# Gated DeltaNet trunk on 8 cores: A's unit on GpSimd, decayed keys on ScalarE, an earlier w_out request, exponentials a half earlier

## The chip, the cores and the metric

The kernel runs as one launch on the 8 cores of one Trainium2 chip, all in float32 (TensorE also takes float32 rounded to fp32r). The time is that of the slowest core, in device microseconds, and a kernel's time is the median of several runs.

## The reference

One layer: a gated DeltaNet mixer and a SwiGLU feed-forward, each behind an RMSNorm, and a last RMSNorm, for 512 tokens of width 1024. Cut to what matters here:

```python
x = x + gdn_mixer(rmsnorm(x), w_in, conv_w, a_log, dt_bias, norm_w, w_out)
x = x + swiglu(rmsnorm(x), w_gate, w_up, w_down)
return rmsnorm(x)

# gdn_mixer: 8 key heads, 16 value heads, width 128
qkv = silu(causal_conv4(h @ w_in)); q, k = l2norm(q), l2norm(k)
L = strict_lower((beta * k) @ k.T * decay)          # in each chunk
u, w = solve(L + I, [beta * v, beta * k * exp(gc)]) # unit lower triangular
for chunk in chunks:                                # state S, 128 x 128 a head
    v_new = u - w @ S
    o = (q * exp(g)) @ S + (q @ k.T * decay) @ v_new
    k_dec = k * exp(g_last - g)                     # the decayed keys
    S = S * exp(g_last) + k_dec.T @ v_new
out = (rmsnorm(o) * silu(z)) @ w_out
```

## The kernel before

Each core owns 64 tokens and computes all 512 tokens of its window (those ahead of its own) for keys and values, in chunks of 128 tokens (NT = 4). The 16 value heads go in 8 groups of two, `a` = 0 and 1; a group has one key head. It is written per engine, each engine's program a list in fixed order with semaphores between them.

A group of `delta_rule(g)` has 8 halves, n = 0 to 7, half n for level n // 2 and value head n % 2. They invert I + N blockwise: the 16 x 16 diagonal blocks first, then levels 5, 6, 7 double the block. In a half TensorE multiplies `yr` by the masked `pmat` (L1000, L1007), ScalarE copies the result back to `yr` (L1375), and VectorE masks the next `pmat` (L1815). Behind the halves comes the window: TensorE transposes (L1018), ScalarE copies to `xmat` (L1404), TensorE computes the residual with A (L1032), VectorE makes `fmat` of it (L1835), TensorE refines (L1050), VectorE adds to `yfin` (L1847), and ScalarE puts the unit matrix into `yr` for the next group (L1312, `take_unit`).

Beside that three things of other groups run in the same lists:

- The state of group g - 1 goes through its four chunks. `HOP_AT` (L147) names the step of each hop: TensorE `z` (L932), ScalarE's copy to `zbuf` (L1346), TensorE `s` with the decayed keys `kdec` (L939), VectorE's `state` (L1758, L1760), TensorE `k` (L911), VectorE `rbuf` (L1747). Hop `k` of chunk 2 is at the start of half 4, that of chunk 3 at the start of half 6.
- TensorE fills in the projections of later groups (L758), 24 items of three matmuls a group, by `FILL` (L79). Their weights come in 128-column tiles over SP's queue; GpSimd splits each into a cast (`whi`, L714) and a remainder (`wlo`, L716), half a tile at a time: six units a group, in a ring of three. VectorE takes the sums out (`raw`, L1530) and convolves (L1576): values in halves 0 to 2, keys of group g + 2 in halves 5 to 7, behind ScalarE's first tap (L1298, half 4).
- A of later groups. GpSimd masks the decay arguments of group g + 2 (`mask_rows`, L531 to L537) behind its second unit, once the rows have come from DRAM. ScalarE takes the exponentials (`decay`, L1267, four of 128 x 128 for each head) in the halves of `DECAY_HALVES` (L149). In the window VectorE computes the column factors (L1590) and A = k k^T times factor times decay (`times_decay`, L1609). SP stores A to DRAM (`store_a`, L558) and loads its diagonal blocks; VectorE solves these in four parts in halves 3 to 6 (`solve`, L1642; products L1635, sums L1640). SP stores the solution (`store_solved`, L571) and loads it spread over partitions (`load_packed`, L576); VectorE multiplies it into `pmat` (`spread_solved`, L1695 to L1701), ahead of `fmat`. `unit_plus_n` (L1613, instruction L1618) adds the unit matrix to A, once A is stored: on VectorE in half 3 for group g + 1, before ScalarE's `take_a` (L1301) casts it in halves 6 and 7.

`decayed_keys` (L691, instruction L698) multiplies the keys `ktok` by a factor per token, on GpSimd, behind its sixth unit of the group and once the state of group g - 1 has read the old ones.

SP's queue is in order: for each group and tile u = 0, 1, 2 it asks for a weight tile, at u = 0 it waits for the solve, stores it, waits and loads the packed blocks, and then, in the first four groups, asks for one 2 MB tile of w_out (L641). At the end, once all weight tiles are used, it asks for the first three FFN tiles.

## Time and profile before

| | us |
|---|---|
| median of 3 runs (lowest, highest) | 517.08 (514.42, 521.11) |
| the profiled execution, its own time | 513.41 |
| its span, first to last instruction, slowest core (4) | 511.6 |
| spans of the eight cores | 493.1 to 511.6 |
| TensorE busy | 430.9 (84%) |
| VectorE busy | 300.5 (59%) |
| ScalarE busy | 241.7 (47%) |
| GpSimd busy | 144.1 (28%) |

Half 0 of group g starts on TensorE at 134.3, 180.2, 223.6, 267.5, 312.5, 356.4 and 397.5 us for g = 1 to 7; the groups end at about 427 us, and the rest is w_out and the FFN. In the rows PE is TensorE, PEld its weight load, DVE VectorE, ACT ScalarE, POOL GpSimd, SPq the queue of SyncE. A timeline line has start, duration, engine, line, operation, output <- inputs, shapes and count, and in brackets the idle time before it with what ended it. A merged line (x2, x4) spans several instructions. PEclk is the granted TensorE clock as a share of full speed. A wait for several semaphores is put down to the last one.

### The profile page before, as it was taken

The numbers are of one execution on the slowest core, as the hardware profiler recorded it, in microseconds if no ns is written. First come the engines' busy times: TensorE is split into PE (matmuls) and PEld (weight loads), VectorE is DVE, ScalarE is ACT, GpSimd is POOL, SyncE is SP. The second block draws the span as 40 slices with busy tenths as digits, with TensorE's granted clock in tenths as the row PEclk, the third lists the DMA queues.
The fourth block names the chain that finished last, engine by engine and source line by source line (L and its number), as shares of the span: only waits on it lengthen the run. The fifth ranks groups of instructions, "written<-read, shape, count | busy, mean of one in ns | idle before, by whom it ended". The sixth has DMA issues, their size and how long they took to land.

```text
span 511.6 us, 6910 instructions; the slowest of 8 cores (493.1 to 511.6 us)
## 1 busy us (share of the span) xinstructions
PE 430.9 (84%) x2439; PEld 310.7 (61%) x2439; DVE 300.5 (59%) x680; ACT 241.7 (47%) x604; POOL 144.1 (28%) x141
## 2 busy tenths in 40 slices
PE   2899886389887997897798889779994999899996
PEld 1567454267776886686587678658773667333432
DVE  2973693974777577588768758976773535200000
ACT  4434732058535755674674556458354544112111
POOL 2531131435435163244517315452110010000000
PEclk9999998879899898999999889999997899999999
DMA  8996896014510650461164024121008759999990
GB/s 210 333 326 171 192 269 214 6 42 163 182 42 6 212 155 36 158 188 43 17 235 133 1 52 131 41 50 45 6 6 268 250 180 315 374 295 337 330 388 21
DMA packets 36082, 82.16 MB, mean 161 GB/s; under 512 B 18064, under 2 KB 27216, under 8 KB 32592
## 3 DMA queue, kind: packets, MB, share of 16 engines
q1 hardware_dynamic: 36048, 81.72, 49.8%
q8 instruction: 20, 0.33, 0.3%
q14 instruction: 14, 0.11, 0.1%
HBM read 76.70 MB, written 5.01 MB: 160 GB/s over the span
## 4 chain that ended last, share of the span: by engine, by line
PE 47%; DVE 27%; DMA 15%; issue 5%; ACT 3%; POOL 1%; SPq 1%; DVEq 0%
PE bank L758 11%; PE bank L1146 8%; DMA packed<-solved 5%; PE bank L1007 4%; PE bank L1167 4%; DVE blk_t L1635 3%; PE bank L808 3%; PE bank L1000 3%; DVE pmat L1815 3%; DVE amat L1618 3%; DMA solved<-blk_x 3%; DVE amat L1609 3%; PE bank L911 3%; DMA wraw<-in_kv_tiles 2%; DVE va L1576 2%
## 5 line engine op out<-in xcount | busy, mean ns | idle before, releaser
L1375 ACT CAST yr<-bank 128x256 fp32r<-128x256 f32 (+1 forms) x128 | 54.9, 481 | 105.6 <-PE bank L1007 105.5
L758 PE MATMUL bank<-h_hi,wlo 128*128 128x512 f32 x192 | 87.0, 453 | 11.6 <-DVE wlo L1490 9.2
L758 PE MATMUL bank<-h_hi,whi 128*128 128x512 f32 x192 | 79.6, 414 | 0.0
L758 PE MATMUL bank<-h_lo,whi 128*128 128x512 f32 x192 | 78.8, 410 | 0.0
L714 POOL CAST whi<-wraw 128x512 fp32r<-128x512 f32 x47 | 34.3, 729 | 153.2 <-PE bank L758 132.0
L716 POOL TENSOR_TENSOR wlo<-wraw,whi 128x512 fp32r<-128x512 f32 x47 | 66.3, 1411 | 3.8
L1007 PE MATMUL bank<-yr,pmat 128*128 128x256 f32 (+1 forms) x256 | 44.9, 300 | 11.0 <-DVE pmat L1815 11.0
L758 PEld LDWEIGHTS bank<-h_hi,wlo 128*128 128x128 f32 x192 | 38.5, 200 | 18.9 <-issue 10.4
L1000 PE MATMUL bank<-pmat,yr 128*128 128x128 f32 x192 | 33.6, 300 | 18.5 <-DVE pmat L1815 15.2
L1000 PEld LDWEIGHTS bank<-pmat,yr 128*128 128x128 f32 x192 | 29.3, 204 | 31.1 <-DVE pmat L1815 20.8
L1007 PEld LDWEIGHTS bank<-yr,pmat 128*128 128x128 f32 x256 | 36.7, 204 | 14.9 <-DVE pmat L1815 14.1
L1576 DVE SCALAR_TENSOR_TENSOR va<-raw,cols,va 128x512 f32<-128x512 f32 x48 | 41.3, 914 | 7.1 <-ACT va L1289 7.1
L758 PEld LDWEIGHTS bank<-h_hi,whi 128*128 128x128 f32 x192 | 38.3, 199 | 9.2
L758 PEld LDWEIGHTS bank<-h_lo,whi 128*128 128x128 f32 x192 | 38.9, 202 | 4.2 <-issue 0.2
L698 POOL TENSOR_TENSOR kdec<-ktok,cd 128x512 f32<-128x512 f32 x16 | 19.9, 1263 | 48.8 <-PE bank L939 48.8
L1701 DVE TENSOR_TENSOR pmat<-packed,cst 128x512 fp32r<-128x512 f32 x16 | 10.8, 714 | 37.7 <-DMA packed<-solved 37.7
L1815 DVE TENSOR_TENSOR pmat<-bank,cst 128x512 fp32r<-128x512 f32 x48 | 32.3, 677 | 0.0
L1747 DVE SCALAR_TENSOR_TENSOR rbuf<-bank,gates,vn 128x128 f32<-128x128 f32 x48 | 14.6, 346 | 29.6 <-PE bank L911 17.8
L1907 DVE TENSOR_TENSOR acts<-bank,sg 128x256 f32<-128x256 f32 (+1 forms) x6 | 2.4, 402 | 44.5 <-ACT sg L1461 44.5
L1146 PE MATMUL bank<-big,h 128*64 128x512 f32 x64 | 28.3, 595 | 0.0
L911 PE MATMUL bank<-state,kf 128*128 128x256 f32 x42 | 14.3, 422 | 15.8 <-DVE state L1760 15.8
L1576 DVE SCALAR_TENSOR_TENSOR kf<-raw,cols,kf 128x512 f32<-128x512 f32 x24 | 23.4, 976 | 4.9 <-ACT kf L1298 4.4
(222 smaller groups left out, 823.4 us busy)
## 6 DMA issues: line engine op xcount, KB each, us to landing
big<-in_wide_tiles SPq DMA_DIRECT2D x6, 2048.0 KB, 15.7
wraw<-in_kv_tiles SPq DMA_DIRECT2D x23, 512.0 KB, 5.7
late<-in_ffn_tiles SPq DMA_DIRECT2D x5, 2048.0 KB, 16.1
big<-in_out_tiles SPq DMA_DIRECT2D x4, 2048.0 KB, 10.4
big<-in_ffn_tiles SPq DMA_DIRECT2D x4, 2048.0 KB, 10.5
dcmat<-decay_rows SPq DMA_DIRECT2D x8, 512.0 KB, 4.5
unsolved<-amat SPq DMA_DIRECT2D x8, 512.0 KB, 5.3
last<-in_ffn_tiles SPq DMA_DIRECT2D x2, 2048.0 KB, 13.2
```

The lines of the kernel that those rows point to most:

```text
L698: nc.gpsimd.tensor_tensor(kdec[:, a, :, :], ktok[g % 2][:, :, :], per_token(cd[:, g, a, :]), ALU.mult).then_inc(kdec_done, 1)
L714: nc.gpsimd.tensor_copy(whi[slot][:, :, :], wraw[n % RAW_RING][:, ks, :]).then_inc(hi_ready, 1)
L716: nc.gpsimd.tensor_tensor(wlo[n % RAW_RING][:, ks, :], wraw[n % RAW_RING][:, ks, :], whi[slot][:, :, :].bitcast(F32), ALU.subtract).then_i ...
L758: mm = nc.tensor.matmul(bank[stream_bank(st)][:, :], w, r[:, k, :], start=(k == 0 and j == 0), stop=(k == KD - 1 and j == 2))
L911: mm = nc.tensor.matmul(chain_in, kf[g % KF_RING][:, t, :], state[:, :, :].rearrange("p a i -> p (a i)"), start=True, stop=True)
L1000: mm = nc.tensor.matmul(b4[a][:, t, :], yr[:, a, t, 1, :], pmat[:, a, t, :], start=True, stop=True)
L1007: mm = nc.tensor.matmul(dst, pmat[:, a, t, :], src, start=True, stop=True)
L1146: mm = nc.tensor.matmul(bank[c % 3][j * OWN:(j + 1) * OWN, 0:width], h2[:, k % HALF, k // HALF, :], slot[:, k, cols], start=(n == 0), stop ...
L1167: mm = nc.tensor.matmul(bank[Y_BANK][hf * OWN:(hf + 1) * OWN, :], acts[:, k0 + k, :], by_rows(slot)[:, k, hf * COLS:(hf + 1) * COLS], star ...
L1375: op = nc.scalar.copy(yr[:, a, 2 * hf:2 * hf + 2, 0:parts, :], pair[:, :, 0:parts, :])
L1576: nc.vector.scalar_tensor_tensor(out=acc, in0=src, scalar=cw[:, g, 1 + tile, j:j + 1], in1=acc, op0=ALU.mult, op1=ALU.add).then_inc(done i ...
L1815: nc.vector.tensor_tensor(pmat[:, a, :, :], b4[a][:, :, :], over_tiles(LEVEL0 + i - 1), ALU.mult).then_inc(pm_done, 1)
```

## The change

- `unit_plus_n` takes an engine as an argument, and stands beside `mask_rows`. For group 0 it is still on VectorE; for the others GpSimd does it, behind its fourth unit of the group (part 3).
- `decayed_keys` moves from GpSimd to ScalarE: for each of the two heads four activations of 128 x 128 with a scale per token, in halves 6 and 7, behind the copy to `yr` and ahead of `take_a`.
- The exponentials of group g + 2 are in halves 2 and 3 instead of 3 and 4.
- SP asks for the tile of w_out ahead of `store_solved` and `load_packed`.
- `spread_solved` stands behind `fmat` instead of ahead of it.

```diff
--- before.py
+++ after.py
@@ -146,10 +146,9 @@
 
 HOP_AT = {("z", 0): "mid0", ("s", 0): "half1", ("k", 1): "start2", ("z", 1): "mid2", ("s", 1): "half3", ("k", 2): "start4",
           ("z", 2): "mid4", ("s", 2): "half5", ("k", 3): "start6", ("z", 3): "mid6", ("o", 3): "half7"}
-DECAY_HALVES = (3, 4)
+DECAY_HALVES = (2, 3)
 DECAY_TILES = 2
 V_TAPS = (0, 1, 2)
-UNIT_HALF = 3
 K_FIRST_TAP = 4
 K_TAPS = (5, 6, 7)
 SOLVE_PARTS = (3, 4, 5, 6)
@@ -536,6 +535,13 @@
             for a in range(2):
                 ops.tensor_tensor(dcmat[:, a, :, :], dcmat[:, a, :, :], over_tiles(UNSEEN), ALU.add).then_inc(arg_done, 1)
 
+        def unit_plus_n(engine, ops, g):
+
+            engine.wait_ge(unsolved_out, 16 * (g + 1))
+            for a in range(2):
+                engine.wait_ge(a_chain, g * 2 + a + 1)
+                ops.tensor_tensor(amat[g % 2][:, a, :, :], amat[g % 2][:, a, :, :], over_tiles(IDENT), ALU.add).then_inc(a_done, 1)
+
         block = ctx.enter_context(nc.Block())
 
         @block.sync
@@ -632,13 +638,13 @@
                         store_a(g + 2)
                     if n < len(KV_ORDER):
                         load_kv_tile(n)
-                    if u == 0:
-                        store_solved(g + 1)
-                        load_packed(g + 1)
                     if u == 0 and g < NZ:
                         s = (g + 2) % SLOTS
                         sp.wait_ge(big_used, g + 3)
                         sp.dma_start(flat_cols(big[s]), out_tiles[g * P:(g + 1) * P, :]).then_inc(big_in[s], 16)
+                    if u == 0:
+                        store_solved(g + 1)
+                        load_packed(g + 1)
                 if g + 2 < GROUPS:
                     load_blocks(g + 2)
                 if g == 1:
@@ -688,19 +694,6 @@
             pool.wait_ge(blocks_zeroed, 1)
             nc.gpsimd.memset(blk_x[:, 0:BASE * BASE:BASE + 1], 1.0).then_inc(blocks_zeroed, 1)
 
-            def decayed_keys(g):
-
-                pool.wait_ge(ktok_copied, g + 1)
-                pool.wait_ge(c_chain, g * 3 + 3)
-                if g > 0:
-                    pool.wait_ge(sn_done, g * 3)
-                for a in range(2):
-                    nc.gpsimd.tensor_tensor(kdec[:, a, :, :], ktok[g % 2][:, :, :], per_token(cd[:, g, a, :]),
-                                            ALU.mult).then_inc(kdec_done, 1)
-
-
-
-
             for m in range(1, GROUPS * UNITS_GROUP):
                 n, hf, slot = m // 2, m % 2, m % RING
                 ks = slice(HALF * hf, HALF * (hf + 1))
@@ -720,10 +713,8 @@
                     mask_rows(pool, nc.gpsimd, 1)
                 elif g >= 0 and part == 1 and g + 2 < GROUPS:
                     mask_rows(pool, nc.gpsimd, g + 2)
-                elif g >= 0 and part == UNITS_GROUP - 1:
-                    decayed_keys(g)
-            for g in range(GROUPS - 2, GROUPS):
-                decayed_keys(g)
+                if g >= 0 and part == 3:
+                    unit_plus_n(pool, nc.gpsimd, g + 1)
 
         @block.tensor
         def _(pe):
@@ -1305,6 +1296,16 @@
                     act.wait_ge(yr_done, (g - 1) * HALVES + 4 + a + 1)
                 nc.scalar.copy(yr[:, a, :, 1, :], amat[g % 2][:, a, :, :]).then_inc(ar_done, 1)
 
+            def decayed_keys(g, a):
+
+                act.wait_ge(ktok_copied, g + 1)
+                act.wait_ge(c_chain, g * 3 + 3)
+                if g > 0:
+                    act.wait_ge(sn_done, g * 3)
+                for t in range(NT):
+                    op = nc.scalar.activation(kdec[:, a, t, :], ktok[g % 2][:, t, :], ACT.Copy, scale=cd[:, g, a, t:t + 1])
+                op.then_inc(kdec_done, 1)
+
             def take_unit(g, a):
 
                 if g > 0:
@@ -1392,8 +1393,10 @@
                         nc.scalar.activation(sz[:, :, :], sz[:, :, :], ACT.Silu).then_inc(sz_done, 1)
                         act.wait_ge(qconv_done, GROUPS)
                         nc.scalar.activation(qs[:, :, :], qacc[:, :, :], ACT.Silu).then_inc(qs_done, 1)
-                    if n >= HALVES - 2 and not is_last:
-                        take_a(g + 1, a)
+                    if n >= HALVES - 2:
+                        decayed_keys(g, a)
+                        if not is_last:
+                            take_a(g + 1, a)
                 if g + 2 < GROUPS:
                     silu_k(g + 2)
                 if g == 0:
@@ -1609,13 +1612,6 @@
                         op = nc.vector.scalar_tensor_tensor(out=amat[g % 2][:, a, t, :], in0=b4[4][:, t, :], scalar=cc[:, g, a, t:t + 1],
                                                             in1=dcmat[:, a, t, :], op0=ALU.mult, op1=ALU.mult)
                     op.then_inc(a_chain, 1)
-
-            def unit_plus_n(g):
-
-                for a in range(2):
-                    dve.wait_ge(a_chain, g * 2 + a + 1)
-                    dve.wait_ge(unsolved_out, 16 * (g + 1))
-                    nc.vector.tensor_tensor(amat[g % 2][:, a, :, :], amat[g % 2][:, a, :, :], over_tiles(IDENT), ALU.add).then_inc(a_done, 1)
 
             def keep_own_decay(g, a):
 
@@ -1729,7 +1725,7 @@
             evac_kv(0, 1)
             for j in range(CONV - 1, -1, -1):
                 convolve_k(1, j)
-            unit_plus_n(0)
+            unit_plus_n(dve, nc.vector, 0)
             evac_kv(0, 2)
             for part in range(4):
                 solve(0, part)
@@ -1797,8 +1793,6 @@
 
                 def beside_level(n):
 
-                    if n == UNIT_HALF and g + 1 < GROUPS:
-                        unit_plus_n(g + 1)
                     if n in V_TAPS:
                         for a in range(2):
                             convolve_v(g, a, CONV - 2 - V_TAPS.index(n))
@@ -1822,8 +1816,6 @@
 
                 evac_with(f"mid{HALVES - 1}")
                 evac_with("window0")
-                if not is_last:
-                    spread_solved(g + 1)
                 if is_last:
                     dve.wait_ge(last_kk_done, 1)
                     dve.wait_ge(c_chain, g * 3 + 3)
@@ -1835,6 +1827,8 @@
                     nc.vector.scalar_tensor_tensor(out=fmat[:, a, :, :], in0=b4[2 + a][:, :, :], scalar=-1.0, in1=over_tiles(IDENT),
                                                    op0=ALU.mult, op1=ALU.add).then_inc(f_done, 1)
                 evac_with("window2")
+                if not is_last:
+                    spread_solved(g + 1)
                 if g + 2 < GROUPS:
                     column_factors(g + 2)
                     times_decay(g + 2)
```

## Rows read from the trace of the kernel before

**Rows 1.** the page, the chain that ended last, shares of the span by engine

```profile
PE 47%; DVE 27%; DMA 15%; issue 5%; ACT 3%; POOL 1%; SPq 1%; DVEq 0%
```

**Rows 2.** waits, whole kernel: who waited for whom, us in total, times, longest

```profile
DVE pmat L1701 <- DMA packed<-solved: 37.7, 8, 9.9
...
DVE fmat L1835 <- PE bank L1032: 16.0, 9, 4.4
```

**Rows 3.** timeline, VectorE, group 3 behind half 3: start, us, instruction [idle before]

```profile
235.68 1.86 DVE L1618 TENSOR_TENSOR amat<-amat,cst 128x512 f32<-128x512 f32 x2
...
238.37 0.68 DVE L1815 TENSOR_TENSOR pmat<-bank,cst 128x512 fp32r<-128x512 f32 x1
```

**Rows 4.** timeline, TensorE, ahead of L911 in half 4 of groups 1, 2, 6

```profile
151.28 0.70 PE L911 MATMUL bank<-state,kf 128*128 128x256 f32 x2 [2.21 <-DVE state L1760]
...
196.17 0.99 PE L911 MATMUL bank<-state,kf 128*128 128x256 f32 x2 [2.36 <-DVE state L1760]
...
370.74 0.70 PE L911 MATMUL bank<-state,kf 128*128 128x256 f32 x2 [1.09 <-DVE state L1760]
```

**Rows 5.** timeline of half 4 to 6 of group 1: ScalarE, VectorE, TensorE

```profile
155.93 1.28 ACT L1274 ACTIVATE dcmat<-dcmat,gates 128x128 f32<-128x128 f32 x4
...
157.85 1.06 DVE L1576 SCALAR_TENSOR_TENSOR kf<-raw,cols,kf 128x512 f32<-128x512 f32 x1 [1.76 <-ACT kf L1298]
...
160.08 0.70 PE L911 MATMUL bank<-state,kf 128*128 128x256 f32 x2 [1.03 <-DVE state L1760]
```

**Rows 6.** timeline of the window of group 2, engines in turn

```profile
217.92 0.69 DVE L1835 SCALAR_TENSOR_TENSOR fmat<-bank,cst 128x512 fp32r<-128x512 f32 x1 [0.20 <-PE bank L1032]
...
218.64 0.61 POOL L714 CAST whi<-wraw 128x512 fp32r<-128x512 f32 x1 [7.82 <-PE bank L758]
...
219.33 1.29 POOL L716 TENSOR_TENSOR wlo<-wraw,whi 128x512 fp32r<-128x512 f32 x1
...
222.03 1.28 DVE L1847 TENSOR_TENSOR yfin<-bank,yr 128x512 f32<-128x512 f32 x2
...
223.57 0.63 PE L1000 MATMUL bank<-pmat,yr 128*128 128x128 f32 x4 [0.38 <-DVE yfin L1847]
```

**Rows 7.** timelines where VectorE and GpSimd work together, and where VectorE is alone

```profile
62.46 2.51 POOL L537 TENSOR_TENSOR dcmat<-dcmat,cst 128x512 f32<-128x512 f32 x2
...
63.87 1.13 DVE L1635 TENSOR_TENSOR blk_t<-blk_a,blk_x 64x16 f32<-64x16 f32 x1
...
143.99 1.40 DVE L1576 SCALAR_TENSOR_TENSOR va<-raw,cols,va 128x512 f32<-128x512 f32 x2
...
231.71 2.85 DVE L1576 SCALAR_TENSOR_TENSOR va<-raw,cols,va 128x512 f32<-128x512 f32 x2
...
126.11 1.71 DVE L1701 TENSOR_TENSOR pmat<-packed,cst 128x512 fp32r<-128x512 f32 x2 [6.60 <-DMA packed<-solved]
```

**Rows 8.** timelines of the window of group 6: VectorE, TensorE

```profile
391.48 1.29 DVE L1701 TENSOR_TENSOR pmat<-packed,cst 128x512 fp32r<-128x512 f32 x2 [9.95 <-DMA packed<-solved]
...
393.43 1.97 PE L1050 MATMUL bank<-yr,fmat 128*128 128x128 f32 x8 [7.00 <-DVE fmat L1835]
```

**Rows 9.** timelines of ScalarE: half 7 and window, groups 2 and 7

```profile
211.05 0.65 ACT L1375 CAST yr<-bank 128x256 fp32r<-128x256 f32 x2 [1.89 <-PE bank L1007]
...
219.79 2.17 ACT L1415 ACTIVATE vn<-bank,nk 128x128 f32<-128x128 f32 x8 [0.67 <-PE bank L1041]
...
421.38 1.07 ACT L1404 COPY xmat<-bank 128x512 f32<-128x512 f32 x2 [0.53 <-PE bank L1018]
```

**Rows 10.** time to landing: L579 (min/median/max), then w_out (page)

```profile
DMA to landing us min/median/max: 2.3/3.4/9.1
...
big<-in_out_tiles SPq DMA_DIRECT2D x4, 2048.0 KB, 10.4
```

**Rows 11.** windows of group 2, half 4: busy us of each engine

```profile
core 4: us, PE busy (x) PEld busy (x) DVE busy (x) ACT busy (x) POOL busy (x), PEclk, DMA share, GB/s
...
196.20:199.60 3.40, 3.40 (x13) 3.06 (x14) 2.40 (x12) 0.65 (x2) 0.00 (x0) 0.54 0.00 0
```

## The prediction

> **What bounds the kernel now.** I read the page first. The chain that ended last is 47% TensorE, 27% VectorE and 15% DMA [rows 1]: no engine is full, two of them hand the work to each other. So the next view is the list of waits. The longest wait of VectorE inside the eight groups is the one for the solved blocks, 37.7 us in 8 waits; the other large one, 16.0 us in 9, is for the residual products of L1032 ahead of fmat [rows 2]. Both come ahead of fmat, one after the other, so either hides the other: this must be settled group by group in the timelines. Then I read the stretches around L1618. In group 3 VectorE does the two unit additions (1.86 us), then until 238.37 the first part of the solve (0.9 us), then the mask of half 4 [rows 3], and TensorE idles until the state that follows that mask. TensorE's idle ahead of L911 in half 4 is 2.21 us in group 1, 2.36 in group 2, 1.37 to 1.39 in groups 3 to 5, 1.09 in group 6 [rows 4]: here VectorE is the bound. In half 6 it idles again, 1.03 us in group 1; there VectorE had waited 1.76 us for kf's first tap, which ScalarE does after 1.28 us of exponentials [rows 5]. The last place is the window behind the halves. In group 2 fmat ends at 218.6, column factors and amat follow, yfin starts at 222.03, ScalarE takes the unit, TensorE starts the next group at 223.57 after 0.38 us idle [rows 6]. So VectorE sets the end of the window too, by the work behind fmat.
>
> **The unit of A moves to GpSimd.** 14 additions leave VectorE's loop, two a group: 2.38, 2.38, 2.83, 1.86, 1.86, 1.86 and 1.28 us in groups 0 to 6 (group 3's is in [rows 3]). If nothing else changed, the idle of [rows 4] would go, 9.8 us in groups 1 to 6. GpSimd does them after its fourth unit. Nothing behind them on its queue is late: its next weight tile is used only in the group's second half. Two additions of this shape took it 2.51 us [rows 7]. The price is what they do to VectorE's instructions that read two SBUF tensors. While GpSimd added (62.46 to 64.97), the solve's first product, 0.17 us when alone, took 1.13 [rows 7]; the whole first part of the solve then took 2.1 us for 0.9. Two convolutions took 1.40 us alone and 2.85 beside GpSimd [rows 7]. Behind GpSimd's fourth unit come, in groups 2 to 5, just this first part of the solve (price 0 to 1.9, one GpSimd addition and a cast; I take 1.1, the nearest row), and in groups 1 and 6, where GpSimd is earlier, the two convolutions of half 2 (0 to 2.4; I take 1.4). Gains: group 1 1.0; group 2 1.7; groups 3 to 5 0.7 each; group 6 -0.1; together 4.7 us. The Trainium skill, page "SBUF — State Buffer", section "SBUF: two separate sides", says that such an instruction and a GpSimd one hold a common port pair by turns, each for its whole length. The row 1.13, ending with GpSimd's addition, agrees with it, and by it alone the price would lie at the upper ends and the gain be near nothing.
>
> **Exponentials a half earlier.** ScalarE does the 1.28 us in half 2 and 3 instead of 3 and 4; it idles before its next copy in both. In half 4 kf's first tap comes 1.28 us earlier. VectorE waited for it in groups 1, 2 and 4 (1.76, 1.47, 0.99 us), but TensorE can use only its own idle in half 6, 1.03, 1.05 and 0.87 (the first in [rows 5]); in groups 3 and 5 there was next to no wait, 0.1 each. Together 3.1 us. The rows of dcmat are masked by then: the mask of GpSimd ends at least two us before half 2.
>
> **spread_solved moves behind fmat.** Its 1.2 us lay under the wait for L1032 in groups 1 to 5 and cost nothing; behind fmat it is in front of column factors, amat and yfin, all on the path of [rows 6]. Worse, GpSimd casts the next tile at 218.64, 0.1 us after fmat, and subtracts at 219.3: spread, which reads packed and a table from SBUF, meets both. Bounds: 1.2 alone, 3.1 if it waits for a cast (0.61) and a subtraction (1.29). The nearest row is the same instruction beside the same cast in group 0, 1.71 for two [rows 7]. I take 1.7: five windows, 8.5 us lost. TensorE then idles 0.4 + 1.7 = 2.1 us there.
>
> **Group 0** comes out at nothing: the unit's 2.38 and the late blocks (fmat 2 us late) are given back by GpSimd's additions beside the query convolutions, and by ScalarE, which has no idle there in halves 6 and 7 and now gets the decayed keys. **Group 6** gains. Its blocks land late, 9.95 us of wait, since three FFN tiles are asked for right behind them, and fmat sits behind spread: TensorE idles 7.00 us for it [rows 8]. With fmat first, the refinement runs while the blocks travel; spread still ends at 392.7, and yfin can follow at once, 1.9 us earlier.
>
> **Decayed keys to ScalarE.** Eight activations with a column took 2.17 us (vn) [rows 9], so 1.07 for each of the two times four. ScalarE had 1.89 us idle before the copy of half 7 in group 2, and behind it takes over some of the idle ahead of xmat. In group 7 that idle is 0.53 [rows 9]: xmat is 0.5 us late, of which L1032 feels 0.2. What GpSimd saves there is not on the path. Bounds: 0 and 1.07 in each of eight groups; I take 0.2 in all.
>
> **w_out asked for earlier.** A tile takes 10.4 us to land, the packed blocks 2.3 to 9.1 [rows 10]. Asked for at the group's start, w_out lands before the solve ends, and the blocks no longer share with it. SP waits for nothing new, its semaphore was passed before group 0. But the blocks are needed 2 to 4 us later than they land anyway, so this is worth nothing beyond group 0. The next weight tile has over 10 us to spare.
>
> **The clock.** After 2.36 us idle the granted clock was 0.54 for 3.4 us [rows 11]. Three idles of this size shrink (groups 1, 2 and 4), five of 2.1 us appear. The bounds are two such falls fewer and five more; at 0.8 us of lost projections I put one fall more on the path, +0.8.
>
> **Sum**, from the profiled execution, 513.41 us (span 511.6): -4.7 - 3.1 + 8.5 - 1.9 + 0.2 + 0.8 = -0.2, so 513.2 us. The median of the runs shown is 517.08, 1.007 of the profiled one; the same share gives 516.9.
>
> **Rivals.** (a) *VectorE is really freed*: GpSimd's additions meet nothing. For it: halves of the two-input instructions fall into GpSimd's gaps; against it, every row where both were busy. Then -9.8 (all idle of rows 4), -4.5 (half 6; freed also in groups 3 and 5, 0.7 each), spread 1.3 a window +6.5, group 0 -1.0, group 6 -1.9, ScalarE +0.2: -10.5, 502.9, or 506.5 against the median. Chance 0.23. (b) *The port decides*: every two-input instruction behind GpSimd's waits for a whole one. For it the 1.13 and 2.85; against it 1.71 where the two merely alternated. Its place is the window, 3.1 us for spread in each of five (+7.0 on my sum), and behind half 3 it takes the relief of 4.7: -0.2 + 11.7 = +11.5, 524.9, or 528.7. It decides once spread costs over 3 us and L1618's relief is gone. This side is slower than before. Chance 0.18. (c) *The change doesn't do what it says*: w_out was never in the way, or the blocks stay late for another reason. The waits of groups 1 and 2, 1.3 us with w_out behind, speak for it. With fmat ahead this costs only group 0's share, some 0.5 us, 517.4; it lies within my case.
>
> **How the numbers follow.** My case, no change, with chance 0.59 has its own range 509 to 523 (spread 1.2 to 2.3 a window, relief 2 to 8 us). The range that should hold 8 of 10 reaches to the others' middles: 504 to 527. A change of 2%, 10.3 us, is about what a measurement of this kernel can tell from none. Rival (a) lies at that line, so its chance is faster's; (b) is slower's: faster 0.23, within 0.59, slower 0.18.
>
> **What would show it.** Right: L1618 on GpSimd at about 2.5 us for two; the first solve product over 0.9 us in groups 2 to 5; idle ahead of L911 in half 4 below 1 us; no wait for kf's first tap; L1701 directly behind L1835 at 1.7 us a pair; TensorE's idle before half 0 near 2 us; group 6 without 7 us ahead of L1050. Wrong: spread at 1.3 and the solve unslowed (then a), or spread near 3 and L911 as late as before (then b); or an idle of ScalarE ahead of its copies gone, so that the decayed keys are on the path.

## The result, and the profile after

The changed kernel takes 527.61 us (median of 4 runs, 526.5 to 529.8) against 515.75 (4 runs, 512.9 to 521.1): 1.026 times as long, interval 1.020 to 1.032. It is slower, and above the predicted range. Some executions are slower because the cores of one die are granted a lower clock; the ratios here leave them out, so a ratio need not be the quotient of the two medians beside it. The profiled execution took 527.97 us (span 526.2, core 1), where the one before took 513.41. In what follows, L749 is the projections (before L758), L902 hop k (L911), L991 and L998 a half's products (L1000, L1007), L1009 the transposes (L1018), L1023 the residual (L1032), L1631 and L1636 the solve (L1635, L1640), L1697 spread, L1827 fmat, L1841 yfin, L543 the unit, L707 and L709 GpSimd's cast and subtraction.

To find where the time went I cut each core's TensorE timeline at two marks: the first product of half 0 and the first transpose behind half 7. From the one to the other are a group's "halves", from there to the next half 0 its "window". Medians over the eight cores, in us:

```
                    g0    g1    g2    g3    g4    g5    g6    g7   sum
halves before     35.0  33.9  35.1  33.5  34.1  32.9  25.8  22.9  253.2
halves after      34.9  33.5  32.4  31.8  32.2  32.9  30.4  22.9  251.0
window before     11.4  10.5  11.5  11.1  10.8  11.2   9.5         76.0
window after      15.5  13.4  13.4  13.2  14.0  14.2   8.3         92.0
```

The halves gained 2.2 us and the windows lost 16.0; 13.8 in all, beside 14.6 between the two profiled executions. So the loss stands in the windows, and in group 6's halves.

The window of group 2 after, VectorE and then GpSimd and TensorE, answers to [rows 6] (columns as there):

```profile
219.05 0.69 DVE L1827 SCALAR_TENSOR_TENSOR fmat<-bank,cst 128x512 fp32r<-128x512 f32 x1 [0.20 <-PE bank L1023]
219.65 1.70 DVE L1697 TENSOR_TENSOR pmat<-packed,cst 128x512 fp32r<-128x512 f32 x2
221.27 1.24 DVE L1596 TENSOR_SCALAR s<-ksum 128x4 f32<-128x4 f32 x1
...
225.69 1.28 DVE L1841 TENSOR_TENSOR yfin<-bank,yr 128x512 f32<-128x512 f32 x2
...
219.77 1.03 POOL L707 CAST whi<-wraw 128x512 fp32r<-128x512 f32 x1 [9.40 <-PE bank L749]
220.88 1.61 POOL L709 TENSOR_TENSOR wlo<-wraw,whi 128x512 fp32r<-128x512 f32 x1
...
225.82 0.33 PE L951 MATMUL bank<-cst,of 128*128 128x128 f32 x1 [1.58 <-DVE of L1774]
227.23 0.63 PE L991 MATMUL bank<-pmat,yr 128*128 128x128 f32 x4 [1.07 <-DVE yfin L1841]
...
228.48 0.63 PE L749 MATMUL bank<-h_lo,whi 128*128 128x512 f32 x1
```

The spread costs the 1.70 us I had taken. But the next instruction, the first column factor, of 128 x 4 elements, takes 1.24 us; it ends at 222.51, where GpSimd's subtraction ends (222.49). In the kernel before it ran between fmat and GpSimd's cast, and took 0.16:

```profile
218.52 0.16 DVE L1593 TENSOR_SCALAR s<-ksum 128x4 f32<-128x4 f32 x1
```

So it is in all the windows of groups 1 to 5 on all eight cores: the factor takes 1.24 or 1.25 us after, and before it took 0.16 in 39 of the 40. That is 1.1 us a window over my sum. Yfin starts 5.95 us behind fmat's end, where it was 3.42: 2.5 us more. TensorE idles 1.58 + 1.07 = 2.65 us where it idled 0.38 [rows 6], and behind it a projection product takes 0.63 us instead of 0.39.

By the rule of the Trainium skill ("SBUF — State Buffer", section "SBUF: two separate sides") GpSimd and a VectorE instruction with two SBUF inputs, or one in a two-port mode, which a tensor_scalar like this factor can enter, lock a shared pair of ports: whichever starts first has it for its whole instruction. The two equal ends agree with it; that the factor was in such a mode is shown by no row.

The first 12 us of a group, windows view, before (core 4) and after (core 1):

```profile
core 4: us, PE busy (x) PEld busy (x) DVE busy (x) ACT busy (x) POOL busy (x), PEclk, DMA share, GB/s
223.60:235.60 12.00, 10.68 (x66) 9.25 (x66) 9.73 (x15) 5.71 (x12) 9.19 (x9) 1.00 0.49 142
```

```profile
227.20:239.20 12.00, 11.91 (x62) 10.19 (x62) 7.20 (x13) 6.12 (x14) 8.57 (x9) 0.86 0.44 131
...
368.90:380.90 12.00, 12.00 (x56) 10.62 (x57) 5.83 (x12) 4.96 (x11) 3.21 (x4) 0.74 0.07 7
```

The granted clock falls from 1.00 to 0.86 behind the longer idle, and in group 6, behind 3.69 us of idle, to 0.74. TensorE is busy for nearly all of the stretch and gets fewer instructions done (62 for 66). The mean over all cores is 1.00 before in each of groups 2 to 6, and 0.79 to 0.89 after.

Half 4 of group 3 answers to [rows 3, 4]; VectorE, GpSimd, TensorE, after:

```profile
240.91 0.59 DVE L1647 TENSOR_SCALAR blk_x<-blk_a 64x8 f32<-64x8 f32 x1
...
241.93 0.98 DVE L1631 TENSOR_TENSOR blk_t<-blk_a,blk_x 64x24 f32<-64x24 f32 x1
...
243.04 0.68 DVE L1809 TENSOR_TENSOR pmat<-bank,cst 128x512 fp32r<-128x512 f32 x1
...
237.50 3.41 POOL L543 TENSOR_TENSOR amat<-amat,cst 128x512 f32<-128x512 f32 x2
...
241.55 1.31 POOL L709 TENSOR_TENSOR wlo<-wraw,whi 128x512 fp32r<-128x512 f32 x1
...
244.28 0.70 PE L902 MATMUL bank<-state,kf 128*128 128x256 f32 x2 [0.82 <-DVE state L1756]
```

The solve's first part takes 2.1 us, the length I had forecast, and the idle ahead of hop k is 0.82 for 1.37. But the collision is not the one I had priced. The additions end (240.91) as this part starts, and its first product is free. Caught are its scaling (L1647), 0.59 us for 0.16, until the end of GpSimd's cast (241.47), and its second product, 0.98 for 0.18, until the end of the subtraction. In groups 2 to 5 of all cores this part takes 2.2 us from its first start to its last end in 28 of 32 cases and 3.4 in the other four; before it took 0.98 in all. The median idle ahead of hop k there is 0.82 for 2.33; the core of [rows 4] had smaller idles than most.

In group 6 the two convolutions of half 2 are caught whole; on ScalarE the decayed keys now stand ahead of the copy to xmat:

```profile
379.93 3.14 DVE L1579 SCALAR_TENSOR_TENSOR va<-raw,cols,va 128x512 f32<-128x512 f32 x2
...
379.53 2.98 POOL L543 TENSOR_TENSOR amat<-amat,cst 128x512 f32<-128x512 f32 x2
...
399.72 1.28 ACT L1306 ACTIVATE kdec<-ktok,cd 128x128 f32<-128x128 f32 x4
...
401.41 1.06 ACT L1407 COPY xmat<-bank 128x512 f32<-128x512 f32 x2
...
402.05 2.05 PE L1023 MATMUL bank<-xmat,amat 128*128 128x128 f32 x16 [1.51 <-ACT xmat L1407]
...
407.45 1.29 DVE L1697 TENSOR_TENSOR pmat<-packed,cst 128x512 fp32r<-128x512 f32 x2 [2.62 <-DMA packed<-solved]
```

TensorE waits 1.51 us for xmat, where it waited 0.24 before. The wait for group 6's packed blocks is 2.62 us, for 9.95 in [rows 8]; the refinement L1041 runs before it, as forecast.

### The profile page after: what moved, and what is told of

Same layout as the page of the kernel before. It is cut to its first block, busy times and chain, and to the rows that moved or that the text cites. A ratio compares the mean times of both kernels' runs of the same rounds, so it can differ in the third digit from the quotient of the medians.

```text
span 526.2 us, 6958 instructions; the slowest of 8 cores (505.0 to 526.2 us)
## 1 busy us (share of the span) xinstructions
PE 441.0 (84%) x2439; PEld 318.1 (60%) x2439; DVE 303.7 (58%) x666; ACT 260.3 (49%) x668; POOL 147.7 (28%) x139
## 4 chain that ended last, share of the span: by engine, by line
PE 51%; DVE 30%; DMA 10%; issue 5%; ACT 3%; SPq 1%; DVEq 0%; ACTq 0%
PE bank L749 14%; PE bank L1137 7%; DVE blk_t L1631 5%; PE bank L998 4%; PE bank L1158 4%; PE bank L991 3%; DVE va L1579 3%; PE bank L799 3%; DVE pmat L1809 3%; DVE amat L1612 3%; PE bank L1023 2%; PE bank L902 2%; DVE pmat L1697 2%; DVE qacc L1712 2%; DMA packed<-solved 2%
## 5 line engine op out<-in xcount | busy, mean ns | idle before, releaser
L749 PE MATMUL bank<-h_hi,wlo 128*128 128x512 f32 x192 | 89.8, 468 | 9.4 <-DVE wlo L1493 8.8
L749 PE MATMUL bank<-h_hi,whi 128*128 128x512 f32 x192 | 81.9, 427 | 0.0
L749 PE MATMUL bank<-h_lo,whi 128*128 128x512 f32 x192 | 81.8, 426 | 0.0
L707 POOL CAST whi<-wraw 128x512 fp32r<-128x512 f32 x47 | 35.6, 758 | 151.3 <-PE bank L749 129.8
L709 POOL TENSOR_TENSOR wlo<-wraw,whi 128x512 fp32r<-128x512 f32 x47 | 69.3, 1474 | 3.8
L991 PE MATMUL bank<-pmat,yr 128*128 128x128 f32 x192 | 35.6, 313 | 29.1 <-DVE pmat L1809 20.7
L991 PEld LDWEIGHTS bank<-pmat,yr 128*128 128x128 f32 x192 | 31.2, 217 | 42.0 <-DVE pmat L1809 26.7
L998 PE MATMUL bank<-yr,pmat 128*128 128x256 f32 (+1 forms) x256 | 46.0, 306 | 12.0 <-DVE pmat L1809 12.0
L749 PEld LDWEIGHTS bank<-h_hi,wlo 128*128 128x128 f32 x192 | 40.4, 210 | 16.4 <-issue 9.9
L998 PEld LDWEIGHTS bank<-yr,pmat 128*128 128x128 f32 x256 | 37.5, 208 | 16.3 <-DVE pmat L1809 15.4
L749 PEld LDWEIGHTS bank<-h_hi,whi 128*128 128x128 f32 x192 | 40.0, 208 | 9.8
L749 PEld LDWEIGHTS bank<-h_lo,whi 128*128 128x128 f32 x192 | 40.5, 211 | 4.7 <-issue 0.2
L1827 DVE SCALAR_TENSOR_TENSOR fmat<-bank,cst 128x512 fp32r<-128x512 f32 x16 | 11.1, 691 | 43.3 <-PE bank L1023 43.3
L1743 DVE SCALAR_TENSOR_TENSOR rbuf<-bank,gates,vn 128x128 f32<-128x128 f32 x48 | 14.6, 346 | 35.0 <-PE bank L902 22.7
L1137 PE MATMUL bank<-late,h 128*64 128x512 f32 (+1 forms) x96 | 24.9, 524 | 0.0
L533 POOL COPY qhat<-dcmat 128x128 f32<-128x128 f32 x7 | 2.7, 386 | 78.7 <-DMA dcmat<-decay_rows 78.7
## 6 DMA issues: line engine op xcount, KB each, us to landing
last<-in_ffn_tiles SPq DMA_DIRECT2D x2, 2048.0 KB, 13.2
```

The costliest lines, as they stand in the source:

```text
L707: nc.gpsimd.tensor_copy(whi[slot][:, :, :], wraw[n % RAW_RING][:, ks, :]).then_inc(hi_ready, 1)
L709: nc.gpsimd.tensor_tensor(wlo[n % RAW_RING][:, ks, :], wraw[n % RAW_RING][:, ks, :], whi[slot][:, :, :].bitcast(F32), ALU.subtract).then_i ...
L749: mm = nc.tensor.matmul(bank[stream_bank(st)][:, :], w, r[:, k, :], start=(k == 0 and j == 0), stop=(k == KD - 1 and j == 2))
L991: mm = nc.tensor.matmul(b4[a][:, t, :], yr[:, a, t, 1, :], pmat[:, a, t, :], start=True, stop=True)
L998: mm = nc.tensor.matmul(dst, pmat[:, a, t, :], src, start=True, stop=True)
L1137: mm = nc.tensor.matmul(bank[c % 3][j * OWN:(j + 1) * OWN, 0:width], h2[:, k % HALF, k // HALF, :], slot[:, k, cols], start=(n == 0), stop ...
```

## The experiments

Most kernels change one thing, runs 8 and 11 several; ratios are to the kernel before, measured on the same chip; windows and halves are medians over the cores of one profiled execution. The first four share one chip (before: 514.2 us), the next four another (514.9), the last three a third (513.9).

**1. The spread back ahead of fmat**, the other four edits kept.

```diff
                 evac_with("window0")
+                if not is_last:
+                    spread_solved(g + 1)
...
                 evac_with("window2")
-                if not is_last:
-                    spread_solved(g + 1)
```

> The changed kernel with spread_solved back ahead of fmat, all else changed. Theory W (the windows: spread behind fmat puts 1.7 us for itself and 1.1 us for a column factor caught beside GpSimd's subtraction on the path, 2.9 us in each of five windows, and the longer idle of TensorE makes its granted clock fall at the start of every group, 0.86 instead of 1.00): windows of groups 1 to 5 back at 10.5 to 11.5 us, the clock of the first 12 us of a group back at 1.00, about 14 us gone, 0.985 to 1.000 of before. Rival U (GpSimd's additions beside VectorE's two-input instructions, and the decayed keys on ScalarE, carry the loss): still 1.015 or more.

Measured: 512.04 us, 0.997 (0.993 to 1.001). Windows 14.4, 10.7, 11.1, 10.8, 10.9, 10.9, 8.1; halves of group 6 26.9. All the loss is gone with this one move, as theory W expected.

**2. Only the spread moved**, in the kernel before.

```diff
-                if not is_last:
-                    spread_solved(g + 1)
...
                 evac_with("window2")
+                if not is_last:
+                    spread_solved(g + 1)
```

> The kernel before with spread_solved behind fmat as the only edit. Theory W: windows of groups 1 to 5 longer by 2.5 to 3 us, first 12 us of a group at a clock of 0.86, 1.02 to 1.04 of before. Rival U: within 0.99 to 1.01.

Measured: 537.85 us, 1.046 (1.038 to 1.054), over the 1.02 to 1.04 expected. Windows, over cores 0 to 3, 13.6, 13.2, 13.2, 13.1, 13.2, 14.1, 7.0. Alone it loses more than the whole change: it is the cause, and of the other edits at least the exponentials (run 4) give something back.

The windows are not all of it. On the same cores the halves of groups 1 to 5 take 175.2 us for 170.3, and those of group 6 27.4 for 25.8, though the edit changes nothing in them; the granted clock in the first 12 us of groups 2 to 6 is 0.86 there for 1.00. That the clock makes these 6.5 us is likely and not shown.

**3. Only the unit on GpSimd.**

```diff
-                    if n == UNIT_HALF and g + 1 < GROUPS:
-                        unit_plus_n(g + 1)
...
+                if g >= 0 and part == 3:
+                    unit_plus_n(pool, nc.gpsimd, g + 1)
```

> The kernel before with the unit of A on GpSimd as the only edit (behind its fourth unit of a group, decayed keys still on GpSimd). Theory W: halves a little shorter in groups 2 to 5, longer in group 6 (two convolutions 3.1 us instead of 1.4), 0.99 to 1.005. Rival U: 1.015 or more, the halves of groups 1 and 6 longer by over 2 us each and none shorter.

Measured: 516.21 us, 1.0045 (1.0003 to 1.0087): no gain. Groups of instructions by line, before and then this kernel (busy us in all, mean ns of one):

```profile
L1635 DVE TENSOR_TENSOR blk_t<-blk_a,blk_x 64x64 f32<-64x64 f32 (+3 forms) x40 | 17.0, 440 | 0.6
...
L1618 DVE TENSOR_TENSOR amat<-amat,cst 128x512 f32<-128x512 f32 x16 | 15.8, 1025 | 2.4 <-DMA unsolved<-amat 2.4
```

```profile
L1637 DVE TENSOR_TENSOR blk_t<-blk_a,blk_x 64x64 f32<-64x64 f32 (+3 forms) x40 | 23.6, 605 | 0.6
L544 POOL TENSOR_TENSOR amat<-amat,cst 128x512 f32<-128x512 f32 x14 | 19.2, 1388 | 0.0
```

The page of this kernel, busy time by engine:

```profile
PE 438.7 (86%) x2439; PEld 317.2 (62%) x2439; DVE 301.1 (59%) x666; ACT 241.8 (47%) x604; POOL 160.8 (31%) x155
```

VectorE lost 14 instructions of some 1 us, and is busy 301.1 us where it was 300.5. 6.6 us came back in the solve's products alone, the same 40 instructions. In half 3 of group 3 both of its first products are caught, each until one of GpSimd's two additions ends:

```profile
231.18 2.58 POOL L544 TENSOR_TENSOR amat<-amat,cst 128x512 f32<-128x512 f32 x2
...
231.39 1.14 DVE L1637 TENSOR_TENSOR blk_t<-blk_a,blk_x 64x16 f32<-64x16 f32 x1
...
232.76 1.05 DVE L1637 TENSOR_TENSOR blk_t<-blk_a,blk_x 64x24 f32<-64x24 f32 x1
```

That is 2.8 us for the part of 0.9, so the 1.86 us removed are spent on the spot, and the idle ahead of hop k stays: 1.42 us for 1.37 in group 3, 2.03 and 1.94 in groups 4 and 5 for 1.38 and 1.39. This case is the mildest of groups 2 to 5. In the other 31 the part takes 3.3 to 3.4 us, since its scaling, a 64 x 8 instruction with one tensor for input, is caught as well (1.28 us for 0.16). The median idle ahead of hop k is 1.94 for 2.33. The halves of groups 2 to 5, which I had expected shorter, are not (137.1 us for 135.6), and those of group 6 are longer, 27.7 for 25.8.

**4. Only the exponentials earlier.**

```diff
-DECAY_HALVES = (3, 4)
+DECAY_HALVES = (2, 3)
```

> The kernel before with the exponentials in halves 2 and 3 as the only edit. My sum had 3.1 us for it: no wait for kf's first tap, TensorE's idle ahead of L911 in half 6 below 0.5 us where it was 1.0, 0.990 to 0.998 of before. If the tap was not what TensorE waits for: 1.000, with the idle moved to half 4 or 7.

Measured: 502.90 us, 0.980 (0.974 to 0.986), a gain of 2.0%, some 10 us, where I had 3.1 and expected 0.990 at best. The halves of groups 1 to 5 are 9.5 us shorter (31.6, 32.2, 32.6, 31.9, 31.7). Half 5 and 6 of group 3, before and then this kernel:

```profile
243.83 0.71 ACT L1298 ACTIVATE kf<-raw,cols 128x512 f32<-128x512 f32 x1
...
244.57 1.58 DVE L1576 SCALAR_TENSOR_TENSOR kf<-raw,cols,kf 128x512 f32<-128x512 f32 x1
...
244.31 1.30 POOL L716 TENSOR_TENSOR wlo<-wraw,whi 128x512 fp32r<-128x512 f32 x1
...
247.32 0.70 PE L911 MATMUL bank<-state,kf 128*128 128x256 f32 x2 [1.49 <-DVE state L1760]
```

```profile
242.69 0.73 DVE L1576 SCALAR_TENSOR_TENSOR kf<-raw,cols,kf 128x512 f32<-128x512 f32 x1
...
243.97 1.28 POOL L716 TENSOR_TENSOR wlo<-wraw,whi 128x512 fp32r<-128x512 f32 x1
...
245.50 0.59 PE L911 MATMUL bank<-state,kf 128*128 128x256 f32 x2
```

In group 3 VectorE had waited next to nothing for kf's first tap, and by that I had counted no gain there. But the tap made it start the convolution just when GpSimd subtracts, and it took 1.58 us; earlier, it takes 0.73, and TensorE's idle of 1.49 us is gone. Groups 3, 4 and 5 all had such a convolution (1.58, 1.64 and 1.57 us before, 0.73 in each here). The idle of half 6 falls by 1.0, 1.1, 1.5, 0.4 and 1.0 us in groups 1 to 5, 5.0 us together. The other 4.5 us of the halves I did not separate. The mean clock behind the first 12 us of groups 1 to 5 is 0.91, 0.90, 0.88, 0.91, 0.93 for 0.89, 0.84, 0.90, 0.86, 0.93, so a part may be the clock's; that is argued and not shown.

**5. Only the decayed keys on ScalarE.**

```diff
+                    if n >= HALVES - 2:
+                        decayed_keys(g, a)
```

> The kernel before with the decayed keys on ScalarE (halves 6 and 7) as the only edit. The four edits without the moved spread gave 0.997 and the exponentials alone 0.980, so 1.7% is lost by unit, keys and w_out together, of which the unit is 0.45%. Theory K (the keys carry most of the rest: ScalarE's 1.07 us falls between its copy to yr, take_a, the silu of kf and xmat, whose idle is used up in group 0 and in windows that follow without slack): 1.005 to 1.015, window of group 0 longer by 2 to 3 us, windows of the others by 0 to 0.4. Rival (the keys are hidden as my sum had it, and unit and keys only add up in combination): 0.998 to 1.003, all windows unchanged.

Measured: 520.90 us, 1.007 (1.001 to 1.013). One stretch of it is longer: the window of group 0, 14.5 us for 11.4, as in all kernels with this edit. ScalarE there, from qs to the copy to xmat, before and then this kernel:

```profile
118.81 0.64 ACT L1394 ACTIVATE qs<-qacc 128x512 f32<-128x512 f32 x1
...
121.94 1.08 ACT L1404 COPY xmat<-bank 128x512 f32<-128x512 f32 x2
```

```profile
119.47 0.63 ACT L1387 ACTIVATE qs<-qacc 128x512 f32<-128x512 f32 x1
119.99 1.28 ACT L1298 ACTIVATE kdec<-ktok,cd 128x128 f32<-128x128 f32 x4
...
122.20 1.30 ACT L1298 ACTIVATE kdec<-ktok,cd 128x128 f32<-128x128 f32 x4
...
124.94 1.07 ACT L1399 COPY xmat<-bank 128x512 f32<-128x512 f32 x2
```

From qs to xmat it is 3.1 us in the one and 5.5 in the other: ScalarE has no idle there, so nothing hides these 2.3 us of the window's 3.1. The ratio lies in theory K's range, and the window 0.1 us above its 2 to 3.

**6. Only w_out asked for ahead of the solve's end.** The diff is that of the change.

> The kernel before with w_out's tiles asked for ahead of the solve's store as the only edit. Expected: the packed blocks land in 2 to 4 us in all of the first seven groups, no wait of over 2 us for them but in group 6; in time nothing, 0.995 to 1.003 (group 0 up to 2 us shorter on the cores where the blocks were late). If w_out in the solve's way was a cost beyond group 0: below 0.993. If asking earlier delays weight tiles or decay rows: above 1.005, with a wait for them in the list.

Measured: 511.37 us, 0.996 (0.991 to 1.001): no difference that the runs can tell.

**7. TensorE kept busy in the window.** The changed kernel, with ten products of h_hi with itself (nothing reads them) in the windows of groups 1 to 5.

```diff
+                def keep_busy(n):
+                    if 0 < g < GROUPS - 2:
+                        for _ in range(n):
+                            nc.tensor.matmul(bank[3][:, :], h_hi[:, 0, 0:P], h_hi[:, 0, :], start=True, stop=True)
...
+                keep_busy(6)
                 if g > 0:
                     hop(g - 1, "turn", NT - 1)
+                keep_busy(4)
```

> The changed kernel with ten extra matmuls of 512 columns (results unused) on TensorE in the windows of groups 1 to 5, six ahead of the transpose of the output, four ahead of half 0, where it idles 1.6 and 1.1 us; nothing else differs, and VectorE's chain is untouched. Theory W says the fall of the granted clock to 0.86 in the first 12 us of a group follows this idle: with it filled the clock there is 0.95 to 1.00, and 1 to 2 us a group come back, 0.985 to 0.992 of the changed kernel, so 1.011 to 1.02 of before. If the clock falls for another reason: still 0.86, and 1.026 or more.

Measured: 526.09 us, 1.019 (1.010 to 1.027), beside the 1.026 of the changed kernel, whose interval it overlaps: no gain that the runs can tell. The windows view of group 3's first 12 us, and half 0 on TensorE ahead of it (core 0):

```profile
229.40:241.40 12.00, 10.68 (x66) 9.26 (x66) 9.74 (x15) 7.06 (x17) 9.43 (x8) 1.00 0.47 134
```

```profile
228.02 1.17 PE L1052 MATMUL bank<-h_hi 128*128 128x512 f32 x4
229.34 0.63 PE L991 MATMUL bank<-pmat,yr 128*128 128x128 f32 x4 [0.15 <-issue]
```

The idle behind which the clock fell is filled, and the clock is 1.00 in the first 12 us of groups 2 to 6 on all cores. But only group 6 is the shorter for it, 27.6 us of halves for 30.4 (its window, 10.0 for 8.3, gives 1.7 of them back); groups 1 to 5 take 163.9 us for 162.8.

Two things take back what the clock gives in them. The clock falls later, to 0.90 behind the first 12 us, for 0.94 in the changed kernel. And TensorE and VectorE now reach half 4 while GpSimd is still at its additions; of the solve's first part and of hop k in group 3 of the same core:

```profile
241.43 1.29 DVE L1654 TENSOR_SCALAR blk_x<-blk_a 64x8 f32<-64x8 f32 x1
...
246.02 0.70 PE L902 MATMUL bank<-state,kf 128*128 128x256 f32 x2 [2.04 <-DVE state L1763]
```

In all 32 cases of groups 2 to 5 this part takes 3.3 to 3.4 us, and the idle ahead of hop k is 1.91 to 2.04, where the changed kernel had 2.2 and 0.82 in 28 of them. So this run shows what the fallen clock costs in group 6, 2.8 us of halves, and not what it costs in the others: there its price is mixed with that collision. I had expected 1 to 2 us a group.

**8. Exponentials earlier, and the FFN's first tiles held back**, in the kernel before.

```diff
             sp.wait_ge(units_used, GROUPS * UNITS_GROUP)
+            sp.wait_ge(packed_in, 16 * GROUPS)
```

> The kernel before with the exponentials in halves 2 and 3 and with SP waiting for the last packed blocks before it asks for the first FFN tiles. On the slow cores these blocks landed 9 us after their issue, beside three FFN tiles; alone they take 2.3. Expected: window of group 6 on the slowest cores 7 to 9 us instead of 14, the end 4 to 6 us earlier, 0.968 to 0.975. Rival (the FFN tiles, asked for 2 to 3 us later, then come late for the first gate and up products, which wait for DMA): 0.98 or more with a wait of TensorE for a landing.

Measured: 497.86 us, 0.963 (0.953 to 0.973), below the 0.968 to 0.975 expected; the window of group 6 is 7.6 us for 9.6 with the exponentials alone.

**9. The spread last**, behind times_decay, in the changed kernel.

```diff
                 evac_with("window2")
-                if not is_last:
-                    spread_solved(g + 1)
                 if g + 2 < GROUPS:
                     column_factors(g + 2)
                     times_decay(g + 2)
+                if not is_last:
+                    spread_solved(g + 1)
                     for a in range(2):
                         keep_own_decay(g + 2, a)
```

> The changed kernel with only spread_solved moved once more, from directly behind fmat to behind column_factors and times_decay, ahead of yfin (in group 6, which has neither, nothing changes). Theory (window): two things are lost behind fmat, the spread's own 1.7 us, which stays wherever it is put in the window, and 1.1 us by which the first column factor is caught beside GpSimd's subtraction. Here the factors stand directly behind fmat, beside the cast, and are 0.16 us again; the spread, behind times_decay, meets nothing of GpSimd and is 1.3 us: windows 1 to 1.5 us shorter each than in the changed kernel (some 12.2 for 13.4 us), the time 520 to 524. Rival (any work between fmat and yfin costs its own time only): windows as in the changed kernel within 0.5 us, the time 526 to 528. Rival (whoever is second behind fmat pays the whole of GpSimd's subtraction, here times_decay): times_decay longer by 1 us or more and no gain.

As written, the edit also puts `keep_own_decay`, two short instructions (0.35 us), behind the spread and lets group 6 run them too.

Measured: 517.37 us, 1.006 (0.999 to 1.012), less than the 520 to 524 expected. The windows of groups 1 to 5 are 11.9, 11.9, 11.9, 11.9 and 12.2 us. VectorE and GpSimd in that of group 2, then TensorE:

```profile
222.88 0.69 DVE L1827 SCALAR_TENSOR_TENSOR fmat<-bank,cst 128x512 fp32r<-128x512 f32 x1 [0.20 <-PE bank L1023]
223.49 0.16 DVE L1596 TENSOR_SCALAR s<-ksum 128x4 f32<-128x4 f32 x1
...
224.39 2.16 DVE L1612 SCALAR_TENSOR_TENSOR amat<-bank,cc,dcmat 128x128 f32<-128x128 f32 x8
226.47 1.28 DVE L1697 TENSOR_TENSOR pmat<-packed,cst 128x512 fp32r<-128x512 f32 x2
...
223.61 0.61 POOL L707 CAST whi<-wraw 128x512 fp32r<-128x512 f32 x1 [8.85 <-PE bank L749]
224.30 1.28 POOL L709 TENSOR_TENSOR wlo<-wraw,whi 128x512 fp32r<-128x512 f32 x1
...
229.74 0.63 PE L991 MATMUL bank<-pmat,yr 128*128 128x128 f32 x4 [1.08 <-DVE yfin L1841]
```

With the same work in another order the factor is 0.16 us again, the spread 1.28, GpSimd's own pair shorter too (0.61 and 1.28 for 1.03 and 1.61), and TensorE idles 1.33 us for 2.65. This separates the two parts of the loss. Against the spread ahead of fmat (windows of groups 1 to 5 together 54.4 us), the spread anywhere behind it costs 5.4 us (59.8), its own 1.1 to 1.3 a window; directly behind it, 13.8 us (68.2), 8.4 more. That is 1.7 us a window, of which the rows name 1.5 by the meeting with GpSimd: 1.08 of the factor and 0.42 of the spread. The ratios stand in the same order: 0.997, 1.006 and 1.026.

This run also shows what the fallen clock has to do with the solve. Its first part in groups 2 to 5 takes 2.2 us in the ten cases in which the clock of the group's first 12 us is 0.86 or less, and 2.8 to 3.4 in the 22 in which it is 0.97 or more: with TensorE slower, VectorE comes to it when GpSimd's additions are done.

**10. Only the FFN's tiles held back**, in the kernel before.

> The kernel before with only SyncE's first FFN tiles held back until the packed blocks of group 7 have landed. If the 9.95 us wait for the packed blocks of group 6 is made by these tiles, the blocks land within 3 to 4 us, the window of group 6 is 2 us shorter on the cores on which it was 14 to 15 us (as with the exponentials early, 7.6 for 9.6 us in the median), and the time is 1 to 6 us less than before: 510 to 515. Rival (the FFN then starts later by what the window gains): no difference, within 0.3%.

Measured: 509.18 us, 0.992 (0.987 to 0.996), a gain of some 5 us, where I had expected 1 to 6. The window of group 6 is 7.7 us for 9.5 in the median, and its longest of any core 9.7 for 15.3; on the profiled cores the wait for the packed blocks is 4.64 us for 9.95.

**11. Exponentials, w_out and hold together**, in the kernel before.

> The kernel before with three edits: exponentials in halves 2 and 3, w_out's tiles asked for ahead of the solved blocks, and the first FFN tiles held back until the last packed blocks have landed. If the gains of single edits add (2.0%, 0.4%, and 1.7% of the hold beside the exponentials): ratio 0.959, some 495 us. Rival (w_out's 0.4% was chance): as without it, 0.963, 497 to 498 us.

Measured: 501.66 us, 0.978 (0.971 to 0.985), far from the 0.959 of adding gains. Between this and run 8 the intervals overlap, and they are from two chips: w_out adds nothing that shows, and whether the pair without it is worth 3.7% or less stays open. Both beat both kernels.

## Why the prediction was wrong

I forecast "no change", as a small difference of large terms. The step that failed first is the price of the moved spread, "I take 1.7: five windows, 8.5 us lost": the windows lost 13.1. Behind it stands a premise that failed in the window and in the solve alike, that GpSimd's price falls on "VectorE's instructions that read two SBUF tensors": short ones with one tensor for input paid it too. The terms, in us of the profiled sum:

```
                                        forecast   measured
group 0 (halves and window)                  0        +4.0
halves of groups 1 to 5                   -7.1        -6.7
windows of groups 1 to 5                  +8.5       +13.1
group 6 (halves, window)            +0.1, -1.9  +4.6, -1.2
together                                  -0.2       +13.8
```

(the forecast of the halves is its unit, exponentials and clock; the +0.2 for the keys is in the sum alone.)

- **The window (+4.6 missed).** The step "I take 1.7" had the spread's own length to 0.01 us in all five windows. It priced the instruction and not what stands behind it: the spread delays the column factor until GpSimd's subtraction, 1.1 us more in each. The rows of runs 2 and 9 show it (1.25 and 0.16 us for the factor). I had named this meeting only for the spread itself. Rival (b) had the place, and had the unit's relief eaten up, as it is alone (run 3); its 528.7 us is the nearest of my times to the 527.6. That nearness is in part luck: it let the spread itself take 3.1 us, and that stayed at 1.70.
- **Group 0 (+4.0 missed).** The step "comes out at nothing" noted that ScalarE has no idle there and then let a saving of GpSimd's pay for it. Run 5 shows the window of group 0 3.1 us longer with the keys alone. The rest is the spread: 15.5 us for the 14.4 of run 1.
- **Group 6 (+5.2 missed).** Two costs in the halves: the unit beside the convolutions (3.14 us for two, 1.40 alone in [rows 7]; run 3 has the halves at 27.7 us for 25.8, 1.9), which I had at 0.1 net, and the clock fallen behind the window ahead (2.8 by run 7), which I had not placed here. One in the window: TensorE waits 1.3 us longer for xmat, behind the keys. The forecast gain in its window came on the cores where the blocks land late (windows of 12.1 to 15.3 us before, 11.8 to 12.4 after), and on the others, where there was nothing to gain, it is a loss (6.8 us to 8.3): the term -1.9 was read from one such core and is -1.2 in the median.
- **The halves (right in sum, from two wrong terms).** The unit, forecast at -4.7 us, is worth nothing alone (run 3, +0.45%). I took one collision of 1.1 us, bounded at 1.9, where the solve's first part grows by 2.3 to 2.4, the scaling and both products caught. In the changed kernel the engines meet otherwise: the part grows by 1.2 in most cases, and the idle ahead of hop k falls by 1.5 us. With the clock back at 1.00 (runs 1 and 7) it is 3.3 to 3.4 us again in all but one case: that relief came with the fallen clock (see run 9), and I had not forecast it. The exponentials, forecast at -3.1 us, are worth some 10 alone (run 4), half of which I can name. Together with the fallen clock the halves gave -6.7 us.
- **The clock (+0.8 forecast).** It fell behind all five windows and not once. That cost 2.8 us in group 6 (run 7). In groups 1 to 5 of the changed kernel its price stays open; in run 2, where nothing else changes in the halves, they are 4.9 us longer on cores 0 to 3.
- **w_out (0 forecast).** Right as far as the runs can tell (run 6).

The single edits give 4.6 - 2.0 + 0.45 + 0.7 - 0.4 = +3.4%, the change as a whole +2.6%: the two agree within their intervals (the singles' add up in squares to 1.4%). The other four edits together gave 0.997 (run 1) where their singles make 0.988; that difference, too, is within the intervals (1.1% for the singles, 0.4% for run 1), so no run shows an interaction in the time. Not tried were the unit at another place on GpSimd's queue, and the other edits together without the unit.

## What to carry to other kernels

An instruction put on a path costs its own time and what it does to the meeting of the instructions behind it with another engine's: when one moves, read again who stands beside whom for the next few instructions. Count short instructions with a single SBUF input among those that can be caught. Work shifted to GpSimd may come back in VectorE's other instructions, and whether it does can hang on a microsecond of timing: compare VectorE's busy total before and after, not the instructions left. An engine without idle in one group of a loop hides nothing there, whatever it has in the others, so price the first and last groups by their own rows.

## What the runs showed of the hardware

- A VectorE operation of 128 x 4 elements with one tensor for input took 1.24 us beside GpSimd's subtraction and 0.16 us where it ran ahead of GpSimd's pair. In the first case both end within 0.02 us. One of 64 x 8 elements took 1.28 or 1.29 us beside GpSimd's additions, 0.59 beside its cast and 0.16 alone: in these rows the short ones are caught like the large.
- GpSimd pays too: its subtraction took 1.61 us beside the spread and 1.28 beside amat (which has an operand in a PSUM bank), its pair of unit additions 3.41 us in the changed kernel and 2.58 in run 3.
- The granted clock in the first 12 us of groups 2 to 6 went with TensorE's idle at the end of the window ahead (medians and means over the cores): 0.35 to 0.5 us and 1.00 (before); 0.4 us, and 1.42 ahead of group 6, and 1.00 (run 7); 1.33 to 1.36 us and 0.88 to 1.00 (run 9); in the changed kernel 2.66 to 2.68 us and 0.86 to 0.89, and 3.70 us and 0.79 ahead of group 6. Filling the idle with products that nothing reads brought the clock back to 1.00, and the time hardly at all.
